# Two neighbouring rows of w_down on each partition, and gate/up columns in runs of 64

## The chip, the cores and the metric

The kernel runs on one core of one Trainium2 chip. The metric is the device time of one execution in microseconds; the number given for a kernel is the median of several runs. A percentage is always of that time.

## The reference, cut to what matters

The program is one decoder block: a mixing part (gated DeltaNet heads and causal pooling, then an output projection) and a mixture of 32 experts, of which each of the 512 tokens uses 4. Only the experts' part matters here:

```python
def expert_block(args):
    e, tok, wt = args
    xb = xt[tok]
    gu = xb @ w_gate_up[e] + b_gate_up[e]              # w_gate_up[e]: (1024, 2048)
    gate = jnp.minimum(gu[:, :D_EXPERT], SWIGLU_LIMIT)
    up = jnp.clip(gu[:, D_EXPERT:], -SWIGLU_LIMIT, SWIGLU_LIMIT)
    act = (up + 1.0) * gate * jax.nn.sigmoid(SWIGLU_ALPHA * gate)
    yb = act @ w_down[e] + b_down[e]                   # w_down[e]: (1024, 1024)
    return yb * wt.astype(yb.dtype)[:, None]
```

All weights are float32 in HBM. Over the 32 experts w_gate_up holds 256 MB and w_down 128 MB, and each byte of them is loaded once.

## The kernel before, in words

The mixing part and the routing run first, in about the first 300 us of the profile. Then the experts are visited one after the other, each with one or more blocks of 32 token slots (`SLOTS`).

The weights come in units of 1 MB. An expert has 12 units (`NU`): 8 gate/up units (`NGU`) and 4 down units. `ring` holds 20 units (`RING`), each 8 KB on each of the 128 partitions. `unit_src` (L293) and `unit_dst` (L300) name the two sides of a unit's transfer. A gate/up unit is 128 rows of w_gate_up, one row of 8 KB on each partition. A down unit is 256 rows of w_down of 4 KB each; partition p takes row p and row 128 + p of the unit, so each partition gets two separate runs of 4 KB.

SyncE's queue issues all of these transfers (`load_unit`, L367). In `refill`, a unit's slot is loaded again once TensorE has used it in the last block of its expert (`w_used`), and once the unit four places ahead of it in the order has landed (`AHEAD`, the wait at L449). So at most four units are under way at a time.

TensorE works in four column groups of 32 (`q`): group q takes a quarter of the output columns and writes PSUM partitions 32q to 32q + 31. For one block it does, in this order:

- the gate/up biases (`gate_up_bias`, L1884);
- 8 gate/up units for each of two halves of the columns (`gate_up_unit`, L1892); the second half runs `LAG` = 4 units behind the first;
- the gathering of the next block's tokens (`gather`, L1858) and its slot numbers (L1867);
- the down bias (L1935) and the 4 down units (`down`, L1944), whose third unit is the first that waits for the second half of the activations (`actt_ok`).

Two more down passes of the first blocks are at L1924.

The function `quarter` (L231) says which columns group q takes of a unit, a half at a time: for gate and for up, four runs of 32 columns, 128 apart. So after the sum, partition 32q + slot holds the columns 128j + 32q + i of its half (j = 0 to 3, i = 0 to 31).

VectorE applies the clamps (`swiglu_half`, L1286 and L1287, which read PSUM and write `gc` and `uc` in `cat`), multiplies (L1290, L1293), and turns blocks of 32 by 32 (L1294) into `actT`, whose partition 32q + i then holds hidden unit 128c + 32q + i for chunk c. That is row 32q + i of chunk c of w_down, which the down matmul takes from the ring. ScalarE computes the sigmoid (L835) and the weighted output (L843), and GpSimd scatters the rows of a block to HBM (L596). VectorE's transpose of the gathered tokens is L1256.

Of the kernel before, what the change touches and what calls it, by code (L numbers as in the profile page):

```python
# [16 lines left out]
ALU, ACT, AX = mybir.AluOpType, mybir.ActivationFunctionType, mybir.AxisListType  # L17

P = 128
# [13 lines left out]
SLOTS = 32  # L33
# [6 lines left out]
LIMIT, ALPHA = 7.0, 1.702  # L40
# [4 lines left out]
UNIT = 2 * D  # L45
NGU = KD
# [7 lines left out]
def moe_block(nc, x, attn_norm_w, w_in, conv_w, a_log, dt_bias, dn_norm_w, pool_w, pool_scale, w_out,  # L54
# [3 lines left out]
    with ctx:  # L58
        def sb(name, shape, dt=F32):
            return ctx.enter_context(nc.sbuf_tensor(name, shape, dt))  # L60

        def sem(name):
            return ctx.enter_context(nc.semaphore(name))


        ring = sb("ring", [P, RING * UNIT])
# [44 lines left out]
        def early(*dims, dt=F32):  # L111
# [88 lines left out]
        selu = sb("selu", [96, SLOTS], BF16)  # L200
        seld = sb("seld", [96, SLOTS], BF16)
        xgT = cat[:, 2304:2560]
        gc, sg, uc, act_, actT = [cat[:, a:a + 256].rearrange("p (n c) -> p n c", n=2)
                                  for a in (2560, 2816, 3072, 3328, 3584)]
# [14 lines left out]
        ps = ctx.enter_context(nc.psum_tensor("ps", [P, 8, 512], F32))  # L219
# [10 lines left out]

        def quarter(v, q, half):  # L231

            return v.rearrange("p s (j r) -> p s j r", r=P)[:, :, 4 * half:4 * half + 4, SLOTS * q:SLOTS * (q + 1)]

        def bc(v, n, at):

# [35 lines left out]
        gub_used, w_used, gc_ok, uc_step, sg_ok, act_ok, actt_ok, dnb_used, ys_ok, scattered, rowi_ok = [sem(n) for n in (  # L272
            "gub_used", "w_used", "gc_ok", "uc_step", "sg_ok", "act_ok", "actt_ok", "dnb_used", "ys_ok",
            "scattered", "rowi_ok")]
# [18 lines left out]
        def unit_src(e, u):  # L293

            if u < NGU:
                return w_gate_up[0, bass.ds(e, 1), u * P:(u + 1) * P, :].rearrange("a p c -> (a p) c")
            c = 2 * (u - NGU)
            return w_down[0, bass.ds(e, 1), c * P:(c + 2) * P, :].rearrange("a (c p) n -> p (a c) n", c=2)

        def unit_dst(slot, u):  # L300
            v = ring[:, slot * UNIT:(slot + 1) * UNIT]
            return v if u < NGU else v.rearrange("p (c n) -> p c n", c=2)

        def slot_of(j, u):

# [39 lines left out]
        def _(sp):  # L345
# [20 lines left out]
            def load_unit(e, u, slot):  # L366
                sp.dma_start(unit_dst(slot, u), unit_src(e, u)).then_inc(slot_in[slot], 16)  # L367
# [501 lines left out]
        def _(dve):  # L869
            V = nc.vector  # L870
            link = chain(dve, dve_step)

            def step(ins, s, count):

                ins.then_inc(s, 1)
                dve.wait_ge(s, count)
# [67 lines left out]
            for hh in range(2):  # L944
                r = slice(CH * hh, CH * (hh + 1))
# [40 lines left out]
            for hh in range(2):  # L986
                r = slice(CH * hh, CH * (hh + 1))
# [291 lines left out]
            def swiglu_half(g, half, done, b, to=actT, told=actt_ok, by=1):  # L1279

                n = 2 * g + half
                if half == 0:
                    dve.wait_ge(gu_half, g + 1)
                else:
                    dve.wait_ge(w_used, done)
                V.tensor_scalar(gc[:, half], ps[:, b, 0:P], LIMIT, None, ALU.min).then_inc(gc_ok, 1)  # L1286
                step(V.tensor_scalar(uc[:, half], ps[:, b, P:2 * P], -LIMIT, LIMIT, ALU.max, ALU.min),  # L1287
                     uc_step, n * 2 + 1)
                dve.wait_ge(gc_ok, n + 1)
                step(V.scalar_tensor_tensor(out=uc[:, half], in0=uc[:, half], scalar=1.0, in1=gc[:, half], op0=ALU.add,  # L1290
                                            op1=ALU.mult), uc_step, n * 2 + 2)
                dve.wait_ge(sg_ok, n + 1)
                step(V.tensor_tensor(act_[:, half], uc[:, half], sg[:, half], ALU.mult), act_ok, n + 1)  # L1293
                V.transpose(to[:, half], act_[:, half]).then_inc(told, by)  # L1294
# [71 lines left out]
            link(V.tensor_copy(tab[0:1, E + 1:USED], ps[0:1, 6, 0:2 * P]))  # L1366
            step(V.tensor_scalar(tab[0:1, USED:VISIT], nbf[0:1, 2, :], float(NU), float(-NU), ALU.mult, ALU.add), tab_ok, 1)
            swiglu_half(0, 0, None, gu_bank(0), actT_first[0])
            rows_T(3)
            swiglu_half(0, 1, NU, gu_bank(1), actT_first[0], by=3)  # L1370
            swiglu_half(1, 0, None, 4, actT_first[1], told=act_side)
            for i in range(2):
                slots_of_first(i)
# [52 lines left out]
        def _(pe):  # L1426
# [263 lines left out]
            for n in range(NCH):  # L1690
                for hh in range(2):
                    last = mm(ps[rows(hh), 7, 4 * n:4 * n + 4], ba_part[:, CH * n:CH * (n + 1)], S4[:, hh:2 * H:2],
                              start=True, stop=True)
# [44 lines left out]
            for n in range(NCH):  # L1738
                for hp in range(2):
                    for hh in range(2):  # L1740
                        c = 2 * n + hp
# [35 lines left out]
            for n in range(1, 6):  # L1777
                m, lo = (NQKV + H + 1) + (n - 1) // 2, 4 * ((n - 1) % 2)
# [26 lines left out]
            for b in range(TB - 1):  # L1805
                n = 2 * b + 2
# [64 lines left out]
            def landed(e, u):  # L1871
                slot, turn = slot_of(e, u)
                pe.wait_ge(slot_in[slot], (turn + 1) * 16)
                return ring[:, slot * UNIT:(slot + 1) * UNIT].rearrange("p (s c) -> p s c", s=2)

            def gate_up_bias(g, banks):

                bias = bias3[:, 0:2 * D].rearrange("p (s c) -> p s c", s=2)
                pe.wait_ge(xgt_ok, g + 1)
                if not isinstance(g, int):  # L1880
                    pe.wait_ge(actt_ok, 2 * g)
                for half in range(2):
                    for q in range(Q):
                        last = mm(ps[SLOTS * q:SLOTS * (q + 1), banks[half], 0:2 * P].rearrange(  # L1884
                            "p (s j i) -> p s j i", s=2, j=4), selu[:, :], quarter(bias, q, half), start=True, stop=False)
                last.then_inc(gub_used, 1)

            def gate_up_unit(e, u, half, banks, x, skip):

                w = landed(e, u)  # L1890
                for q in range(Q):
                    last = mm(ps[SLOTS * q:SLOTS * (q + 1), banks[half], 0:2 * P].rearrange(  # L1892
                        "p (s j i) -> p s j i", s=2, j=4), x[:, SLOTS * u:SLOTS * (u + 1)],
                        quarter(w, q, half), start=False, stop=u == NGU - 1)
                if half:
                    last.then_inc(w_used, 1 + (skip if u == NGU - 1 else 0))
                elif u == NGU - 1:
                    last.then_inc(gu_half, 1)

            def gate_up(e, banks, x=xgT, skip=0, between={}):  # L1900

                for u in range(NGU + LAG):
                    if u < NGU:
                        gate_up_unit(e, u, 0, banks, x, skip)
                    if u >= LAG:
                        gate_up_unit(e, u - LAG, 1, banks, x, skip)
                    for work in between.get(u, ()):
                        work()
# [40 lines left out]
            def expert_block(g, e):  # L1949

                gate_up_bias(g, (gu_bank(0), gu_bank(1)))
                gate_up(e, (gu_bank(0), gu_bank(1)))
                gather(g + 2, g + 1)
                numbers(g + 1)
                down(g, e)

            def numbers_first():
# [6 lines left out]
            pe.wait_ge(bias_home, 2 * 16)  # L1964
            pe.wait_ge(sel_step, 1)
            gate_up_bias(0, (gu_bank(0), gu_bank(1)))
            gate_up(0, (gu_bank(0), gu_bank(1)), skip=NU - NGU, between={2: [lambda: gather(2, 1)]})
            pe.wait_ge(first_ok, 1)
            gate_up_bias(1, (4, 5))
            gate_up(0, (4, 5), x=xgT_1, skip=NU - NGU, between={  # L1970
                1: [counts_spread],
# [16 lines left out]
            for k in range(TOPK):  # L1988
                for half in range(2):
                    mm(ps[:, 4 + half, :], ident_late, pairs_in[:, TB - 1, bass.ds(k * D + half * 512, 512)], start=k == 0,  # L1990
                       stop=False)
# [30 lines left out]
```

## Time and profile before

| | |
|---|---|
| median of 3 runs | 1319.78 us (1319.22 to 1320.02) |
| profiled execution, its span | 1318.7 us |
| TensorE matmul busy | 1266.5 us, 96% |
| TensorE weight load busy | 745.6 us, 57% |
| VectorE busy | 516.0 us, 39% |
| ScalarE, GpSimd busy | 191.2 us and 162.9 us |
| moved by DMA | 455.73 MB, of it read from HBM 432.53 MB |
| transfers ring<-in_w_down_dram | 128 of 1024 KB |
| transfers ring<-in_w_gate_up_dram | 256 of 1024 KB |

The span goes from the first to the last instruction of the profiled execution. The page states no other time of that execution; the median of the runs is 1.1 us above its span. "PE" is TensorE, "PEld" its weight loads, "DVE" VectorE, "ACT" ScalarE, "POOL" GpSimd and "SPq" SyncE's queue. Busy shares are averages over a program whose parts have different limits, so the sections that follow read the stretches one by one. A DMA share a little above 1 comes of packets that overlap.

### The profile page before, as it was taken

How to read it: one execution, taken by the hardware profiler on the slowest of the kernel's cores; microseconds unless marked ns; L12 is line 12 of the kernel's file. 1: busy time of each engine (PE TensorE's matmuls, PEld its weight loads, DVE VectorE, ACT ScalarE, POOL GpSimd, SP SyncE). 2: the span in 40 equal slices, each digit the busy share in tenths (PEclk: the TensorE clock that was granted, in tenths of full speed). 3: DMA queues.
4: the chain of work that ended last, by engine and by line, in shares of the span. 5: the costliest groups of instructions: out<-in, count | busy, mean ns of one | idle time of the engine just before them, and what ended most of it. 6: DMA issues, size and time to landing. Idle time of an engine off the chain costs nothing.

```text
span 1318.7 us, 52720 instructions
## 1 busy us (share of the span) xinstructions
PE 1266.5 (96%) x21837; PEld 745.6 (57%) x21837; DVE 516.0 (39%) x1734; ACT 191.2 (14%) x439; POOL 162.9 (12%) x267
## 2 busy tenths in 40 slices
PE   8999999999999999999999999999999999988885
PEld 4545655445565665565565665656656655645552
DVE  6554223347243343343343333333433433422237
ACT  3431123332000000000000000000000000000002
POOL 4100430122101001011011011011011010100111
PEclk9999999999999999999999999999999999999998
DMA  7453131509999999999999999999999999999997
GB/s 235 140 188 125 33 130 51 219 33 374 414 395 410 417 415 416 411 416 416 418 408 416 409 418 414 417 412 417 413 410 417 414 416 407 417 418 417 419 422 286
DMA packets 96888, 455.73 MB, mean 346 GB/s; under 512 B 11057, under 2 KB 23018, under 8 KB 63498
## 3 DMA queue, kind: packets, MB, share of 16 engines
q1 hardware_dynamic: 92784, 445.69, 83.9%
q0 software_dynamic: 3888, 8.40, 1.7%
q8 instruction: 86, 1.41, 0.4%
q14 instruction: 24, 0.20, 0.0%
q10 hardware_dynamic: 106, 0.04, 0.0%
HBM read 432.53 MB, written 23.27 MB: 346 GB/s over the span
## 4 chain that ended last, share of the span: by engine, by line
PE 57%; DMA 39%; DVE 2%; issue 1%; POOL 0%; SPq 0%; DVEq 0%; ACT 0%; POOLq 0%; ACTq 0%
DMA ring<-in_w_gate_up_dram 22%; PE ps L1892 20%; DMA ring<-in_w_down_dram 16%; PE ps L1468 11%; PE ps L1944 9%; PE ps L1488 4%; PE ps L1858 3%; PE ps L1529 2%; DMA x_rows_dram<-cat,rowi 1%; PE ps L1884 1%; PE ps L1522 1%; PE ps L1924 1%; PE ps L1935 1%; PE ps L1430 0%; DMA ring<-x_rows_dram 0%
## 5 line engine op out<-in xcount | busy, mean ns | idle before, releaser
L1892 PE MATMUL ps<-ring,cat 128*32 128x256 f32 x9856 | 553.6, 381 | 11.1 <-DMA ring<-in_w_gate_up_dram 10.9
L1892 PEld LDWEIGHTS ps<-ring,cat 128*32 128x32 f32 x9856 | 304.2, 110 | 229.9 <-DMA ring<-in_w_gate_up_dram 14.7
L1944 PE MATMUL ps<-ring,cat 128*32 128x256 f32 x4800 | 276.1, 379 | 13.3 <-DMA ring<-in_w_down_dram 13.1
L1944 PEld LDWEIGHTS ps<-ring,cat 128*32 128x32 f32 x4800 | 142.1, 110 | 119.1 <-DMA ring<-in_w_down_dram 19.1
L1468 PE MATMUL ps<-hbuf,ring 128*128 128x512 f32 x320 | 147.7, 607 | 1.7 <-DVE hbuf L917 1.7
L1262 DVE TENSOR_REDUCE wslot<-ps 128x2 f32<-128x6 f32 x75 | 12.3, 164 | 318.7 <-ACT cat L843 317.1
L596 POOL DMA_INDIRECT pair_rows_dram<-cat,rowi x73 | 72.8, 998 | 445.3 <-ACT cat L843 445.3
L835 ACT ACTIVATE cat<-cat 128x128 f32<-128x128 f32 x154 | 47.7, 310 | 529.6 <-DVE cat L1286 529.6
L1858 PE MATMUL ps<-hbuf,cat 128*32 128x256 bf16 x2432 | 104.9, 273 | 1.1 <-DVE cat L1386 1.1
L1286 DVE TENSOR_SCALAR cat<-ps 128x128 f32<-128x128 f32 x154 | 44.7, 291 | 135.9 <-PE ps L1892 135.8
L1468 PEld LDWEIGHTS ps<-hbuf,ring 128*128 128x128 f32 x320 | 58.8, 191 | 68.4 <-issue 66.7
L843 ACT ACTIVATE cat<-ps,wslot 128x256 f32<-128x256 f32 x75 | 35.6, 475 | 368.3 <-PE ps L1944 362.1
L1858 PE MATMUL ps<-aux,cat 128*32 128x256 bf16 x1216 | 87.2, 273 | 0.0
L1858 PEld LDWEIGHTS ps<-hbuf,cat 128*32 128x32 bf16 x2432 | 66.6, 97 | 17.2 <-DVE cat L1386 1.6
L592 POOL TENSOR_TENSOR rowi<-rowj,qcol 128x1 int32<-128x1 int32 x75 | 16.0, 213 | 417.6 <-DMA pair_rows_dram<-cat,rowi 389.6
L1381 DVE COPY selu<-E 96x32 bf16 x75 | 13.3, 178 | 124.5 <-issue 124.5
L1488 PE MATMUL ps<-ring,cat 128*128 128x512 f32 x128 | 58.5, 600 | 2.3 <-DVE ring L1177 1.4
L1386 DVE TENSOR_TENSOR cat<-iotaf,rank 128x512 bf16 x75 | 51.9, 692 | 12.0 <-DVE gie L1382 12.0
L1294 DVE STREAM_TRANSPOSE cat<-cat 128x128 f32<-128x128 f32 x154 | 48.0, 312 | 5.3
L1293 DVE TENSOR_TENSOR cat<-cat 128x128 f32<-128x128 f32 x154 | 45.1, 293 | 5.2
L1290 DVE SCALAR_TENSOR_TENSOR cat<-cat 128x128 f32<-128x128 f32 x154 | 45.0, 292 | 5.3
L1287 DVE TENSOR_SCALAR cat<-ps 128x128 f32<-128x128 f32 x154 | 43.1, 280 | 0.0
(363 smaller groups left out, 818.7 us busy)
## 6 DMA issues: line engine op xcount, KB each, us to landing
ring<-in_w_gate_up_dram SPq DMA_DIRECT2D x256, 1024.0 KB, 10.0
ring<-in_w_down_dram SPq DMA_DIRECT2D x128, 1024.0 KB, 10.0
ring<-in_w_in_dram SPq DMA_DIRECT2D x10, 1024.0 KB, 6.3
pair_rows_dram<-cat SPq DMA_DIRECT2D x4, 2048.0 KB, 11.0
ring<-pair_rows_dram SPq DMA_DIRECT2D x4, 2048.0 KB, 20.6
ring<-in_w_out_dram SPq DMA_DIRECT2D x1, 4096.0 KB, 12.7
ring<-in_x_dram SPq DMA_DIRECT2D x4, 512.0 KB, 5.3
x_rows_dram<-ring SPq DMA_DIRECT2D x2, 1024.0 KB, 10.5
```

The lines of the kernel that those rows point to most:

```text
L596: G.indirect_dma_start(out=into, out_offset=bass.IndirectOffsetOnAxis(ap=rowi[:, 0:1], axis=0), in_=ys, in_offset=None, bounds_check=limit ...
L835: A(sg[:, half], gc[:, half], ACT.Sigmoid, scale=ALPHA).then_inc(sg_ok, 1)
L1286: V.tensor_scalar(gc[:, half], ps[:, b, 0:P], LIMIT, None, ALU.min).then_inc(gc_ok, 1)
L1290: step(V.scalar_tensor_tensor(out=uc[:, half], in0=uc[:, half], scalar=1.0, in1=gc[:, half], op0=ALU.add, op1=ALU.mult), uc_step, n * 2 + 2)
L1293: step(V.tensor_tensor(act_[:, half], uc[:, half], sg[:, half], ALU.mult), act_ok, n + 1)
L1294: V.transpose(to[:, half], act_[:, half]).then_inc(told, by)
L1386: step(V.tensor_tensor(hot[:, :, :, :], slots, mine, ALU.is_equal), hot_ok, count)
L1468: last = mm(bank(m % 2), win[:, piece % 3, k, m % 2 * P:(m % 2 + 1) * P], hT[:, k, :], start=k == 0, stop=k == KD - 1)
L1488: last = mm(bank(n % 2), catT[:, k, b * P:(b + 1) * P], wout[:, k, 512 * half:512 * (half + 1)], start=i == 0, stop=i == KD - 1)
L1858: last = mm(ps[SLOTS * q:SLOTS * (q + 1), 2, 0:QD].rearrange("p (j i) -> p j i", i=SLOTS), hot[:, b, 0, :], rows, start=b == 0 and n == 0, ...
L1892: last = mm(ps[SLOTS * q:SLOTS * (q + 1), banks[half], 0:2 * P].rearrange("p (s j i) -> p s j i", s=2, j=4), x[:, SLOTS * u:SLOTS * (u + 1 ...
L1944: last = mm(ps[SLOTS * q:SLOTS * (q + 1), 1, 0:QD], actT[:, c // 4, SLOTS * (c % 4):SLOTS * (c % 4 + 1)], w[:, i, q * QD:(q + 1) * QD], st ...
```

## The change

A down unit's partition p now takes rows 2p and 2p + 1 of the unit's 256 rows. They are neighbours in HBM, and so one run of 8 KB. The hidden unit that lies on a partition has to follow: chunk c (0 or 1) of a unit now holds the rows 2p + c. For that, `quarter` gives group q runs of 64 columns, 256 apart, and VectorE's first two operations read each run of 64 in the order even, odd. The sums are the same, in another order. The numbers of instructions, of transfers and of bytes do not change.

```diff
         def quarter(v, q, half):
 
-            return v.rearrange("p s (j r) -> p s j r", r=P)[:, :, 4 * half:4 * half + 4, SLOTS * q:SLOTS * (q + 1)]
+            pairs = v.rearrange("p s (m r) -> p s m r", r=2 * P)
+            return pairs[:, :, 2 * half:2 * half + 2, 2 * SLOTS * q:2 * SLOTS * (q + 1)]
+
+        def in_order(v):
+
+            return v.rearrange("p (m i c) -> p m c i", m=2, c=2)
+
+        def chunked_half(v):
+
+            return v.rearrange("p (m c i) -> p m c i", m=2, c=2)
...
-            c = 2 * (u - NGU)
-            return w_down[0, bass.ds(e, 1), c * P:(c + 2) * P, :].rearrange("a (c p) n -> p (a c) n", c=2)
+            r = 2 * P * (u - NGU)
+            return w_down[0, bass.ds(e, 1), r:r + 2 * P, :].rearrange("a (p c) n -> (a p) (c n)", c=2)
 
         def unit_dst(slot, u):
-            v = ring[:, slot * UNIT:(slot + 1) * UNIT]
-            return v if u < NGU else v.rearrange("p (c n) -> p c n", c=2)
+            return ring[:, slot * UNIT:(slot + 1) * UNIT]
...
-                V.tensor_scalar(gc[:, half], ps[:, b, 0:P], LIMIT, None, ALU.min).then_inc(gc_ok, 1)
-                step(V.tensor_scalar(uc[:, half], ps[:, b, P:2 * P], -LIMIT, LIMIT, ALU.max, ALU.min),
+                V.tensor_scalar(chunked_half(gc[:, half]), in_order(ps[:, b, 0:P]), LIMIT, None, ALU.min).then_inc(gc_ok, 1)
+                step(V.tensor_scalar(chunked_half(uc[:, half]), in_order(ps[:, b, P:2 * P]), -LIMIT, LIMIT, ALU.max, ALU.min),
                      uc_step, n * 2 + 1)
...
                         last = mm(ps[SLOTS * q:SLOTS * (q + 1), banks[half], 0:2 * P].rearrange(
-                            "p (s j i) -> p s j i", s=2, j=4), selu[:, :], quarter(bias, q, half), start=True, stop=False)
+                            "p (s m r) -> p s m r", s=2, m=2), selu[:, :], quarter(bias, q, half), start=True, stop=False)
...
                     last = mm(ps[SLOTS * q:SLOTS * (q + 1), banks[half], 0:2 * P].rearrange(
-                        "p (s j i) -> p s j i", s=2, j=4), x[:, SLOTS * u:SLOTS * (u + 1)],
+                        "p (s m r) -> p s m r", s=2, m=2), x[:, SLOTS * u:SLOTS * (u + 1)],
                         quarter(w, q, half), start=False, stop=u == NGU - 1)
```

## Rows read from the trace of the kernel before

**Rows 1.** The page: busy tenths in 40 slices of the span, clock, DMA and its rate.

```profile
PE   8999999999999999999999999999999999988885
PEclk9999999999999999999999999999999999999998
DMA  7453131509999999999999999999999999999997
GB/s 235 140 188 125 33 130 51 219 33 374 414 395 410 417 415 416 411 416 416 418 408 416 409 418 414 417 412 417 413 410 417 414 416 407 417 418 417 419 422 286
```

**Rows 2.** Windows: stretch, length, busy us (x instructions), granted clock, DMA share, GB/s.

```profile
380.00:1135.00 755.00, 748.60 (x15548) 452.94 (x15544) 280.81 (x1091) 66.47 (x182) 72.67 (x122) 1.00 1.01 414
1135.00:1280.00 145.00, 127.42 (x2496) 75.12 (x2488) 45.83 (x176) 10.47 (x29) 11.55 (x21) 0.96 1.02 418
```

**Rows 3.** Waits of PE, 366 to 1135 us: total us, times, longest.

```profile
PE ps L1944 <- DMA ring<-in_w_down_dram: 6.4, 8, 1.3
```

**Rows 4.** The same view, 1135 to 1280 us.

```profile
PE ps L1892 <- DMA ring<-in_w_gate_up_dram: 10.9, 8, 2.8
PE ps L1944 <- DMA ring<-in_w_down_dram: 6.7, 5, 1.4
```

**Rows 5.** Waits of SyncE's queue over the whole span.

```profile
SPq L449 <- DMA ring<-in_w_gate_up_dram: 358.3, 206, 3.2
SPq L449 <- DMA ring<-in_w_down_dram: 240.6, 120, 3.5
...
SPq L367 <- PE ps L1892: 54.6, 38, 6.4
```

**Rows 6.** The chain that ended last, 290 us to the end: start, us, what.

```profile
by line: DMA ring<-in_w_gate_up_dram 27.6%; PE ps L1892 25.8%; DMA ring<-in_w_down_dram 20.2%; PE ps L1944 11.4%; PE ps L1858 4.2%; DMA x_rows_dram<-cat,rowi 1.6%; issue 1.1%; PE ps L1884 0.9%; PE ps L1924 0.7%; PE ps L1935 0.7%; DMA ring<-
...
865.37 9.96 DMA ring<-in_w_down_dram
...
906.78 1.07 PE ps L1944 x16
908.07 6.91 PE ps L1892 x128
...
916.70 3.46 PE ps L1944 x64
...
1134.96 10.02 DMA ring<-in_w_gate_up_dram
...
1269.62 9.91 DMA ring<-in_w_down_dram
1279.58 1.11 PE ps L1944 x16
```

**Rows 7.** DMA view: 5 us stretches of 4 KB packets, from 460 and from 1175.

```profile
DMA packets 531, 2.04 MB, mean 409 GB/s; under 512 B 32, under 2 KB 32, under 8 KB 531
...
DMA packets 550, 2.06 MB, mean 412 GB/s; under 512 B 47, under 2 KB 47, under 8 KB 549
```

**Rows 8.** The same view: stretches of 8 KB packets, from 445 and from 1250.

```profile
DMA packets 286, 2.09 MB, mean 418 GB/s; under 512 B 32, under 2 KB 32, under 8 KB 32
...
DMA packets 289, 2.11 MB, mean 421 GB/s; under 512 B 32, under 2 KB 32, under 8 KB 32
```

**Rows 9.** Timeline of one block: start us, us, engine, line, operation.

```profile
801.98 0.31 DVE L1294 STREAM_TRANSPOSE cat<-cat 128x128 f32<-128x128 f32 x1
...
802.89 0.29 DVE L1286 TENSOR_SCALAR cat<-ps 128x128 f32<-128x128 f32 x1 [0.60 <-PE ps L1892]
...
803.10 0.28 DVE L1287 TENSOR_SCALAR cat<-ps 128x128 f32<-128x128 f32 x1
...
804.07 0.31 DVE L1294 STREAM_TRANSPOSE cat<-cat 128x128 f32<-128x128 f32 x1
...
804.36 3.63 PE L1944 MATMUL ps<-ring,cat 128*32 128x256 f32 x64
```

**Rows 10.** The two lines' matmuls: duration ns min/median/max, first and last start.

```profile
L1892 PE MATMUL ps<-ring,cat x9856: 377/379/634, 307.3 to 1287.4; 128*32 128x256 f32 x198
...
L1944 PE MATMUL ps<-ring,cat x4800: 377/379/404, 336.8 to 1292.6; 128*32 128x256 f32 x192
```

## The prediction

> **What bounds the kernel now.** I read the page's slices first [rows 1]. Up to about slice 8 (some 300 us) the DMA engines are mostly idle and TensorE is busy: that is the mixing part, and no down unit is waited for there. From slice 9 on both are full: TensorE at nine tenths or more until slice 35, the DMA engines to slice 38, at 407 to 419 GB/s once started. Two resources are full at once, so busy shares can't say which of them sets the end. The waits can.
>
> The windows split that part in two [rows 2]. From 380 to 1135 us matmuls are busy for 748.6 of 755 us, and PE's waits for weights are 6.4 us in 8 places [rows 3]. From 1135 to 1280 us they are busy for only 127.4 of 145 us, and PE waits 10.9 + 6.7 us for weights [rows 4]. The other side agrees: SyncE's queue, which issues the units, waits at L449 for an earlier unit to land 326 times, 599 us in all, against 54.6 us for TensorE to free a slot [rows 5]. So the transfer stream rarely stands still, and where TensorE does stand, it is for this stream.
>
> The chain of waits shows how the two alternate [rows 6]. A stretch of transfers starts when TensorE frees a slot (865.37), runs through units at the pace of the stream, and ends where a down matmul has waited for the last of them (906.78). Then the chain goes through TensorE until the next such point. After 1134.96 it is transfers alone up to 1279.53. Of the 1029 us from 290 us to the end, 27.6% + 20.2% = 47.8%, or 492 us, is time of weight units; the rest is TensorE and the end of the program. Only a faster stream in these 492 us can move the end.
>
> **The change part by part.**
>
> *The down transfers.* 128 down units move the same 1 MB each, now as 128 runs of 8 KB in place of 256 of 4 KB. This is exactly the shape of a gate/up unit, so the trace of before has the price. I looked at 5 us stretches in which nearly only one kind moves. In 11 stretches of 4 KB packets the rate was 406 to 412 GB/s with a mean of 409.5 [rows 7]; in 17 stretches of 8 KB packets it was 415 to 426 with a mean of 419.8 [rows 8]. The stretches include such scatters of a block's rows as fell into them. A unit of 1.0486 MB thus takes 2.561 us as a down unit and 2.498 us as a gate/up unit: 0.063 us less per down unit.
>
> How many of them count? Four units under way land in 9.96 to 10.02 us, plus some 0.17 us until the next issue in the chain: 2.55 us a unit [rows 6]. The last stretch, 1134.96 to 1279.53, is 144.6 us, 57 units, 19 of them down units: 19 x 0.063 = 1.2 us. The stretches before 1135 are 492 - 142 = 350 us (the 142 are the transfers' own part of the last stretch), 137 units, 46 of them down: 46 x 0.063 = 2.9 us. They lie in 8 stretches of 22 to 103 us, so each brings 0.2 to 0.85 us, and each ends in a wait of PE of up to 1.3 us [rows 3]; together 2.9 of 6.4 us, so the transfers stay the last to arrive at nearly all of these points. The other 63 down units are hidden by TensorE and bring nothing. Sum: 4.1 us off.
>
> The bounds of this term: if the rate difference belonged to the tensor and not to the packet, 0. If all 128 units counted, 8.1 us. I take 4.1.
>
> The Trainium skill ("DMA: Bandwidth & Descriptors", section "Why small descriptors are slow") prices a packet's fixed overhead at about 3 cycles beside one cycle per 32 B. As an estimate from that page, a 4 KB packet costs 131 cycles and an 8 KB one 259, so the smaller packet loses 1.2%, against the 2.5% that the rates show. By that rule alone a down unit would gain 0.029 us and the sum would be 1.9 us. The two disagree by half; I go by the rows.
>
> *SyncE.* The same number of issues. The issue of a down unit lasts no longer than a few tenths of a microsecond and lies beside three other units under way, so it costs nothing either way; if it did show, it could only be in the 0.17 us between links.
>
> *TensorE.* L1892 reads the ring in 4 runs of 64 columns in place of 8 runs of 32; L1944 already reads one run of 256. Both have a median of 379 ns [rows 10], and on the chain 128 of the one take 6.91 us and 64 of the other 3.46 us [rows 6]: 54 ns each. The length of a run is free between 32 and 256, so 64 is free too. 0 us. The bounds: if L1892 took its minimum of 377 ns throughout, 2 ns in 379 of 553.6 us would be 2.9 us less; a like amount more is the other end.
>
> *VectorE.* L1286 and L1287 read PSUM with a step of two elements. No row of before shows such a read. Nearest are the operations themselves, 0.29 and 0.28 us [rows 9]. From below, nothing changes; from above, I take that each element costs double: 0.57 us more per half. The cover: the second half's activations are turned at 804.07 + 0.31 = 804.38, and the first matmul that needs them is the third down unit, half way through the 3.63 us that start at 804.36, at 806.2. The slack is 1.8 us. The first half is turned at 802.29 for matmuls at 804.36, a slack of 2.1 us. While VectorE works, TensorE gathers the next tokens, so even the doubled read is hidden. Value 0. Without the cover it would cost up to 75 x 0.57 = 43 us.
>
> [...]
>
> Against the profiled execution's span: 1318.7 - 4.1 = 1314.6 us. The median of the runs is 1.1 us above the span, so I forecast 1315.7 us.
>
> **The rivals.**
>
> A. *The stream gains, but TensorE takes it back before 1135.* There PE is busy 99.2% of the time [rows 2]; if the eight waits come from how slots are freed and not from the rate, only the last stretch counts: 1.2 us, 1318.6. For it: PE's waits there are under 1% of the stretch. Against it: each of them ends in a transfer, and the chain of transfers before it is unbroken for 22 us or more [rows 6].
>
> B. *The packet's overhead is smaller than the rates say*, because part of the difference is not of the packet (HBM pages, other traffic in the stretches). With half the difference, 2.0 us, 1317.8. This is also where the skill's rule comes out. Against it: the two groups of stretches don't overlap (412 at most, 415 at least).
>
> C. *Nothing*: w_down is slower to read for its place in HBM, and 8 KB runs go at 410 too. 0 us, 1319.8. Nothing in the trace excludes it, since in the expert part all 4 KB weight packets are of w_down.
>
> D. *All down units count*, because the stretches now join and PE's waits vanish: up to 8.1 us, 1311.7. Against it: PE's own work is 748.6 us of 755 before 1135.
>
> E. *Slower: the strided PSUM read makes the activations late.* Its place is the wait at the third down unit. It decides once a half's chain on VectorE grows by more than 1.8 us, i.e. once the two reads cost over four times what they do (0.57 us to 2.4 us). From there each further 0.1 us costs up to 75 x 0.1 = 7.5 us; at five times, 0.5 us beyond the slack, where TensorE sets the pace, that is some 30 us: 1345 to 1350. Against it: nothing in the rows has such a factor.
>
> **How the numbers follow.** A change smaller than about 0.2%, or 2.6 us, can't be told from none. Chances: the forecast 55%; A 10%; B 13%; C 12%; D 5%; E and other ways of slower 5%. The predicted time is that of the likeliest, 1315.7. The forecast's own width is about 1.5 us either way, from the spread of the rates (+-0.015 us a unit) and from TensorE's 2 ns, so a small part of it lies inside 0.2%. Range 1312.8 to 1319.6: it takes in A and B and part of D, and leaves out half of C, E and the far end of D. Faster by over 0.2% (below 1317.1): nearly all of the forecast, D and a little of B, 0.60. Within 0.2%: A, C, most of B and the rest of the forecast, 0.33. Slower: 0.07.
>
> **What would show it.** The DMA packets fall by 32,768, from 96,888 to about 64,100, and stretches of down units run at 418 to 421 GB/s, the packets all of 8 KB. If they stay near 410, C holds. PE's 6.4 us of waits from 366 to 1135 fall to about 3.5, and the last down matmul after the unbroken transfers starts near 1275.5 in place of 1279.6. If PE's waits fall and SyncE's wait for TensorE (54.6 us) grows by as much while the end stays, A holds. L1892 keeps its median of 379 ns. L1286 and L1287 between 0.28 and 0.6 us leave no wait of PE at L1944 for VectorE. A time above 1320, or below 1312, would make the prediction wrong in its mechanism; 1317 to 1319 would mean a mis-sized rate.

## The result and the profile after

The changed kernel takes 1310.14 us, the median of 4 runs (1308.55 to 1312.88), against 1319.9 us for the kernel before (4 runs, 1319.22 to 1320.5). The ratio is 0.9929 with a 95% interval of 0.9915 to 0.9943, so by the ratio the change saves 9.4 us, between 7.5 and 11.2. I had forecast 4.1 us and a range down to 1312.8. The direction was right; the size was not.

The page's slices after answer to [rows 1]:

```profile
PE   8999999999999999999999999999999999989885
PEclk9999999999999999999999999999999999999999
DMA  7453131509999999999999999999999999999997
GB/s 237 140 188 129 34 133 48 222 33 372 416 402 415 421 414 422 415 421 416 420 417 421 413 421 415 421 410 421 416 417 422 417 420 416 420 421 421 421 424 277
DMA packets 80504, 455.73 MB, mean 348 GB/s; under 512 B 11057, under 2 KB 23018, under 8 KB 30730
```

The picture is the same, with TensorE and the DMA engines full from slice 9 on, but the rate of the stream of weights is higher. It now reaches 420 to 422 in most of the slices that stood at 415 to 418. The bytes moved are the same, 455.73 MB. The packets under 8 KB fell by 32,768, to 30,730.

The windows of the two stretches, in the columns of [rows 2]:

```profile
380.00:1135.00 755.00, 754.61 (x15676) 458.99 (x15672) 283.18 (x1098) 66.64 (x183) 72.43 (x122) 1.00 1.01 418
1135.00:1280.00 145.00, 127.84 (x2504) 74.09 (x2496) 46.15 (x180) 10.93 (x30) 12.81 (x21) 0.95 1.01 421
```

In the same 755 us the stream now moves 418 GB/s in place of 414, and TensorE gets through 15,676 matmuls in place of 15,548. PE's waits for weights, first from 366 to 1135 us and then from 1135 to 1270 us, answer to [rows 3, 4]:

```profile
PE ps L1952 <- DMA ring<-in_w_down_dram: 0.3, 1, 0.3
...
PE ps L1952 <- DMA ring<-in_w_down_dram: 12.1, 8, 2.8
PE ps L1900 <- DMA ring<-in_w_gate_up_dram: 4.9, 4, 1.7
```

The 6.4 us in the first stretch went to 0.3, not to the 3.5 that I expected. SyncE's queue still waits mostly for landings (the first two rows of [rows 5] had 358.3 and 240.6 us):

```profile
SPq L457 <- DMA ring<-in_w_gate_up_dram: 356.2, 206, 3.1
SPq L457 <- DMA ring<-in_w_down_dram: 236.1, 120, 4.1
...
SPq L375 <- PE ps L1900: 59.9, 39, 5.8
```

Pieces of the chain that ended last, beside [rows 6]:

```profile
302.86 1.45 PE ps L1866 x48
...
1258.64 10.05 DMA ring<-in_w_down_dram
1268.73 1.98 PE ps L1952 x16
```

The last down unit is waited for until 1268.73 in place of 1279.58 us: 10.9 us earlier. Of these, 2.0 us were there before any expert's work: the first gather starts at 302.86, in the kernel before at 304.90. That part belongs mostly to the profiled execution of before, not to the change. TensorE's granted clock there was 0.83 of full in a stretch in which it was 1.00 after. These windows show it, first before and then after (10 us at 0.83 are 1.7 us of work at full clock lost):

```profile
120.00:130.00 10.00, 10.00 (x151) 6.44 (x148) 3.72 (x6) 1.50 (x3) 0.00 (x0) 0.83 0.31 104
```

```profile
120.00:130.00 10.00, 10.00 (x144) 6.53 (x143) 4.47 (x8) 1.83 (x3) 0.00 (x0) 1.00 0.27 93
```

The 0.83 is a mean of the clock's two levels, 2.4 and 1.2 GHz, over the window. So the experts' part itself is 8.8 us shorter, while the spans differ by 10.2 us. The matmuls (compare [rows 10]) and VectorE's reads of PSUM did not change; of the latter, the first row is of before:

```profile
L1286 DVE TENSOR_SCALAR cat<-ps x154: 250/291/293, 322.9 to 1287.8; 128x128 f32<-128x128 f32 x154
...
L1900 PE MATMUL ps<-ring,cat x9856: 377/379/634, 305.2 to 1278.0; 128*32 128x256 f32 x198
L1294 DVE TENSOR_SCALAR cat<-ps x154: 251/292/294, 320.4 to 1278.4; 128x128 f32<-128x128 f32 x154
```

### The profile page after: what moved, and what is told of

The parts are those of the page before. It is cut to its first block, busy times and chain, and to the rows that moved or that the text cites. A ratio compares the mean times of both kernels' runs of the same rounds, so it can differ in the third digit from the quotient of the medians.

```text
span 1308.5 us, 52719 instructions
## 1 busy us (share of the span) xinstructions
PE 1263.3 (97%) x21836; PEld 744.7 (57%) x21837; DVE 515.7 (39%) x1734; ACT 190.9 (15%) x439; POOL 162.7 (12%) x267
## 2 busy tenths in 40 slices
DMA packets 80504, 455.73 MB, mean 348 GB/s; under 512 B 11057, under 2 KB 23018, under 8 KB 30730
## 4 chain that ended last, share of the span: by engine, by line
DMA 52%; PE 43%; DVE 2%; issue 1%; ACT 1%; SPq 0%; DVEq 0%; POOL 0%; POOLq 0%; ACTq 0%
DMA ring<-in_w_gate_up_dram 32%; DMA ring<-in_w_down_dram 18%; PE ps L1900 12%; PE ps L1476 11%; PE ps L1952 6%; PE ps L1496 4%; PE ps L1866 2%; PE ps L1537 2%; DMA x_rows_dram<-cat,rowi 1%; PE ps L1530 1%; PE ps L1932 1%; DMA ring<-x_rows_dram 0%; PE ps L1892 0%; DVE ring L1429 0%; PE ps L1622 0%
## 5 line engine op out<-in xcount | busy, mean ns | idle before, releaser
L1900 PE MATMUL ps<-ring,cat 128*32 128x256 f32 x9856 | 550.1, 380 | 5.0 <-DMA ring<-in_w_gate_up_dram 4.9
L1900 PEld LDWEIGHTS ps<-ring,cat 128*32 128x32 f32 x9856 | 303.4, 110 | 221.7 <-DMA ring<-in_w_gate_up_dram 7.4
L1952 PE MATMUL ps<-ring,cat 128*32 128x256 f32 x4800 | 278.0, 382 | 12.7 <-DMA ring<-in_w_down_dram 12.4
L1952 PEld LDWEIGHTS ps<-ring,cat 128*32 128x32 f32 x4800 | 143.0, 110 | 118.2 <-issue 10.9
```

The source lines that it names most:

```text
L1952: last = mm(ps[SLOTS * q:SLOTS * (q + 1), 1, 0:QD], actT[:, c // 4, SLOTS * (c % 4):SLOTS * (c % 4 + 1)], w[:, i, q * QD:(q + 1) * QD], st ...
```

## The experiments

Two theories at first, both made after the result. Theory S: the stream of weights sets the end all along; every down unit loaded while the DMA engines are full counts with the 0.06 to 0.075 us that the rates show. Theory C keeps the prediction's count (only units in the transfer stretches of the chain) and makes a unit worth twice as much. A third, T, gives part of the gain to TensorE's longer runs. The kernel before was run again beside each of the three groups of four kernels that follow; its medians were 1320.5, 1320.5 and 1320.2 us. Of each edit the lines that matter are shown; "..." stands for what is left out.

### The transfers alone

```diff
-            c = 2 * (u - NGU)
-            return w_down[0, bass.ds(e, 1), c * P:(c + 2) * P, :].rearrange("a (c p) n -> p (a c) n", c=2)
+            r = 2 * P * (u - NGU)
+            return w_down[0, bass.ds(e, 1), r:r + 2 * P, :].rearrange("a (p c) n -> (a p) (c n)", c=2)
...
```

> The kernel before with the new unit_src and unit_dst alone: down units as 128 runs of 8 KB, gate/up columns and VectorE as before (so each down matmul takes rows of w_down that do not match its hidden units; the sums are wrong, the work is the same). Theory S (the stream of weights sets the end all along, each of the 128 down units counts with 0.06 to 0.075 us, whatever TensorE does beside it): the whole effect, about 1310.5 us. Theory C (only down units in the transfer stretches of the chain of before count, and then with 0.12 us or more each): the whole effect too, about 1310.5 us. Theory T (part of it comes from TensorE's longer runs of columns): 1312 to 1318 us.

Measured: 1311.48 us, ratio 0.9936 (0.9922 to 0.9950), 8.5 us faster than before (6.6 to 10.3): the whole effect, as far as the intervals can tell. That is just outside what T expected; the next kernel decides on T.

### The columns alone

```diff
-            r = 2 * P * (u - NGU)
-            return w_down[0, bass.ds(e, 1), r:r + 2 * P, :].rearrange("a (p c) n -> (a p) (c n)", c=2)
+            c = 2 * (u - NGU)
+            return w_down[0, bass.ds(e, 1), c * P:(c + 2) * P, :].rearrange("a (c p) n -> p (a c) n", c=2)
...
```

> The changed kernel with the old unit_src and unit_dst: down units in two runs of 4 KB each, but gate/up columns in runs of 64 and VectorE's reads of PSUM with a step of two (rows and hidden units do not match; the sums are wrong, the work is the same). Theories S and C: 1319.8 us, no change, with L1286 and L1287 at 0.28 to 0.29 us. Theory T: 1312 to 1318 us, with a median of the gate/up matmuls below 379 ns.

Measured: 1320.95 us, ratio 1.0005 (0.9996 to 1.0014). One execution of its 12 took 4643 us, for a reason that is not known; it is not in the ratio. The columns and VectorE's stepped read cost nothing and bring nothing that could be measured (between 1.8 us lost and 0.5 us won), and T falls.

### The hidden visits, and the others

```diff
+            HIDDEN = (0, 1, 8, 9, 10, 12, 14, 15, 22, 23, 24, 26)
...
+                wide = visit in HIDDEN
```

> The kernel before, with 8 KB runs only in the down units of 12 of the 32 visits (0, 1, 8, 9, 10, 12, 14, 15, 22, 23, 24, 26): those whose down units were under way in stretches that the chain of before gives to TensorE (sums wrong there, work the same). Some 40 of these 48 units fall in the part in which the DMA engines are full. Theory S: 40 x 0.07 = 2.8 us faster, about 1317.0 us. Theory C: nothing, 1319.8 us, since TensorE hides them.

```diff
+                wide = visit not in HIDDEN
```

> The complement of the run before it: 8 KB runs in the down units of the other 20 visits, 80 units, most of them in the transfer stretches of the chain of before (sums wrong there, work the same). Theory S: 80 x 0.07 = 5.6 us faster, about 1314.2 us. Theory C: all of the effect, 9.5 us faster, about 1310.3 us.

The visits were sorted by the chain of before. The down units of visit 8, for example, are issued from 549.9 us on, where the chain runs through TensorE from 533 to 627 us; those of visit 18 from 888.4 us on, within the chain's transfers from 865 to 907 us.

Measured: the 12 visits that the chain gave to TensorE 1317.18 us, ratio 0.9974 (0.9962 to 0.9985), 3.4 us faster (2.0 to 5.0); the other 20 visits 1314.43 us, ratio 0.9957 (0.9943 to 0.9971), 5.7 us faster (3.8 to 7.5). Together 9.1 us, as much as the whole change. The expectation counted 40 units for the first. It should be 44: visit 1's four are issued from 330 us on, where the stream already moves 414 GB/s [rows 1], and only visit 0's are loaded earlier. A unit is worth 3.4 / 44 = 0.077 us in the one and 5.7 / 80 = 0.071 us in the other, the same within their intervals. Theory C, and with it the prediction's count, is refuted: "hidden" units bring their full share.

### Gate/up units in 4 KB runs as well

```diff
-                return w_gate_up[0, bass.ds(e, 1), u * P:(u + 1) * P, :].rearrange("a p c -> (a p) c")
+                return w_gate_up[0, bass.ds(e, 1), u * P:(u + 1) * P, :].rearrange("a (c q) (h n) -> (a q h) c n", c=2, h=2)
...
```

> The kernel before, with every gate/up unit too in two runs of 4 KB on each partition (chunks p and 128 + p of the unit's 256 chunks of 4 KB, so the sums are wrong; bytes, instructions and waits are the same). The suspected cost is taken three times instead of once. Theory S (the stream of weights sets the end all along, a unit in 4 KB runs costs 0.06 to 0.075 us more): of the 256 units some 245 are loaded while the DMA engines are full, 245 x 0.069 = 17 us slower, about 1337 us. Theory P (the price belongs to the tensor w_down or its place in HBM, not to the run's length): 1320 us.

Measured: 1336.8 us, ratio 1.0115 (1.0100 to 1.0131), 15.2 us slower (13.2 to 17.3): 0.062 us for each of 245 units. Its packets and its window:

```profile
DMA packets 129656, 455.73 MB, mean 341 GB/s; under 512 B 11057, under 2 KB 23018, under 8 KB 129034
```

```profile
380.00:1135.00 755.00, 737.90 (x15264) 445.70 (x15260) 275.99 (x1072) 65.37 (x179) 69.98 (x119) 1.00 1.02 407
```

The price does not belong to w_down: with every weight packet at 4 KB the same stretch moves 407 GB/s, with a third of the units so 414, with none 418.

### Neighbouring rows, but still 4 KB runs

```diff
+            v = w_down[0, bass.ds(e, 1), r:r + 2 * P, :].rearrange("a (p c) n -> p (a c) n", c=2)
+            return bass.AP(tensor=v.tensor, offset=v.offset, ap=[[2 * D, P], [D - 64, 2], [1, D]])
```

> The kernel before with down units from neighbouring rows as in the change, but still in two runs of 4 KB: the second run starts 256 B before the first one ends, so that the two cannot be one run (a row's last 256 B are read twice and the sums are wrong; bytes and instructions are the same as before). It separates the length of a run from the distance between a partition's two runs (512 KB before, next to nothing here). Theory L (length): packets of 4 KB, no gain, about 1320 us. Theory N (neighbourhood in HBM): the gain of the change stays, about 1311 us.

Measured: 1322.0 us, ratio 1.0012 (1.0003 to 1.0021). Nothing is gained, 1.6 us are lost. With a partition's two runs side by side in HBM and the packets still at 4 KB, the stream is where it was:

```profile
DMA packets 96889, 455.75 MB, mean 345 GB/s; under 512 B 11057, under 2 KB 23018, under 8 KB 63498
```

```profile
380.00:1135.00 755.00, 747.41 (x15476) 454.45 (x15472) 279.29 (x1085) 66.10 (x181) 71.69 (x121) 1.00 1.01 413
```

It is the length of the run, not the neighbourhood. What the 1.6 us (0.4 to 2.8) are stays open.

### Less work for TensorE in the kernel before

```diff
-                    for n in range(3):
+                    for n in range(3 if landing else 2):
...
```

> The kernel before with one of the three terms of each block's gather left out in the loops (the tokens lose their lowest part; 16 matmuls fewer per block, 75 blocks x 0.44 us = 33 us less work of TensorE; transfers untouched). Theory S: the stream sets the end all along and TensorE's waits for weights grow by what it saves: 1318 to 1320 us. Theory C (the chain alternates, and its parts on TensorE, some 419 of 769 us before 1135 or 34 blocks, are what the end waits for): 34 x 0.44 = 15 us faster, about 1305 us.

Measured: 1319.41 us, ratio 0.9987 (0.9974 to 1.0000), at most 3.4 us and most likely 1.7 us faster. TensorE's work did fall: its window has 727.16 us of busy matmuls where before had 748.60 [rows 2]. Most of the saving came back as waits. PE's waits for weights over the whole experts' part (the second fence, 366 to 1270 us) are 32.9 + 12.7 = 45.6 us in place of 6.4 + 10.9 + 6.7 = 24.0 [rows 3, 4]:

```profile
380.00:1135.00 755.00, 727.16 (x14480) 425.59 (x14472) 279.89 (x1087) 66.10 (x181) 73.46 (x121) 0.99 1.01 413
```

```profile
PE ps L1944 <- DMA ring<-in_w_down_dram: 32.9, 29, 1.7
PE ps L1892 <- DMA ring<-in_w_gate_up_dram: 12.7, 8, 2.5
```

This is the plainest test of how the chain was read. It gave more than half of the time before 1135 us to TensorE, and by that reading 15 of the 33 us taken off TensorE should have shown. At most 3.4 did.

### Half of the down bytes in the changed kernel

```diff
-            def load_unit(e, u, slot):
-                sp.dma_start(unit_dst(slot, u), unit_src(e, u)).then_inc(slot_in[slot], 16)
+            def load_unit(e, u, slot, part=UNIT):
+                sp.dma_start(unit_dst(slot, u)[:, 0:part], unit_src(e, u)[:, 0:part]).then_inc(slot_in[slot], 16)
...
-                    load_unit(following[n // NU - e], n % NU, n % RING)
+                    load_unit(following[n // NU - e], n % NU, n % RING, UNIT if n % NU < NGU else D)
```

> The changed kernel with the refills of down units (all but those of the first 20 units of the order) loading the first 4 KB of each partition only (the second row of each pair is left from what was in the slot; sums wrong; TensorE's work is the same). The stream is 61 MB shorter, 146 us at 418 GB/s, so TensorE must set the end. It shows what TensorE alone allows: the 17.3 us that PE waits for weights in the changed kernel go, 1310 - 17 = 1293 us. If the changed kernel had much more to gain from its stream, it would come out below 1285 us.

Measured: 1289.2 us, ratio 0.9766 (0.9742 to 0.9790) to the kernel before, some 4 us below the expected 1293. The expectation's 61 MB were a slip: the trace has 390.72 MB in place of 455.73, so 65 MB less, some 155 us at 418 GB/s. With that much less of transfers the program is only some 21 us shorter than the changed kernel. PE no longer waits for weights anywhere, and where it stood for them in the changed kernel it is now busy throughout:

```profile
1135.00:1245.00 110.00, 110.00 (x2296) 66.58 (x2292) 41.76 (x162) 9.82 (x27) 11.15 (x20) 1.00 1.01 402
```

So 1289 us is what TensorE's work and the rest of the program allow with this order of work. The stream stands some 21 us above that in the changed kernel and some 31 us in the kernel before.

### Runs of 16 KB, and more units under way

Theory L follows from the runs above: a packet has a fixed cost. From 16 packets to 8 per engine and unit the gain was 0.062 to 0.069 us, so some 8 ns a packet; from 8 to 4 packets it should be half of that, 0.033 us. The packets' own durations agree. In the trace of before, between 1140 and 1260 us, a packet of 4 KB takes 160 ns at the median, one of 8 KB 312 ns: two of the first take 8 ns more than one of the second. The three kernels with pairs compute the reference in full.

```diff
+            if two:
+                return rows.rearrange("a (p c) n -> (a p) (c n)", c=4)
...
```

> One step further in the same direction, on the changed kernel: two down units come as one transfer of 2 MB with four neighbouring rows (16 KB) on each partition, gate/up columns are taken in runs of 128 and VectorE reads PSUM with a step of four; the first visit's four down units still come singly. Theory L (a fixed cost per packet, 16 packets per engine at 4 KB against 8 at 8 KB for 0.066 us, so 8 ns a packet): 4 packets per engine and MB save another 0.033 us a unit, 124 units x 0.033 = 4.1 us below the changed kernel, about 1306.5 us. Rival M (a run is cut into packets of 8 KB at most): no gain, 1310.5 us, or some us slower by the coarser landings.

```diff
+                if two:
+                    return rows.rearrange("a (p c) n -> (a p) (c n)", c=2)
...
+                            rows = h2p[n][:, b, :].rearrange("p (m q i c) -> p q m c i", m=4, q=Q, c=2)[:, q]
...
```

> The kernel of the run before it, with the gate/up units in pairs too: partition p holds rows 2p and 2p + 1 of 256 rows as one run of 16 KB, and the gather takes the tokens' features in the matching order (a step of two in its moving operand); the first 20 units still come singly. 364 units in pairs. Theory L: 364 x 0.033 = 12 us below the changed kernel, about 1298.5 us, where TensorE alone would allow some 1289 us. Rival M: 1310.5 us or slower. If the stepped moving operand slows the gather, its 273 ns grow and TensorE takes part of the gain back.

```diff
-AHEAD = 4
+AHEAD = 6
```

> The kernel of the run before it with three pairs under way (AHEAD 6) in place of two. If two pairs at a time leave the DMA engines short for a moment at each landing, this is 1 to 4 us faster than the run before it; if the stream is even already, the same within 1 us.

> The changed kernel with six units of 1 MB under way (AHEAD 6) in place of four, nothing else. Theory S as measured (the stream runs at the packets' own pace, 418 to 421 GB/s): no change, 1310.5 us within 1 us. If the depth limits the stream, 2 us or more faster.

Measured, as ratios to the kernel before: down units in pairs 1327.01 us, 1.0049 (1.0025 to 1.0074); all in pairs 1330.04 us, 1.0082 (1.0063 to 1.0101); all in pairs and three under way 1319.33 us, 0.9993 (0.9984 to 1.0002); the changed kernel with six single units under way 1313.06 us, 0.9953 (0.9941 to 0.9965). None beats the change, and both numbers that I had written for 16 KB (1306.5 and 1298.5) are missed by 20 us and more. The third pair under way brings 10.7 us, where I had expected at most 4. More depth brings nothing to single units, as theory S has it; with 1313.06 us it came out some 2 us above the expected 1310.5, and the two intervals (0.9915 to 0.9943 for the change, 0.9941 to 0.9965 here) hardly meet, so it may cost a little. Rival M of the expectations, that a run is cut into packets of 8 KB at most, is out: the kernel with all in pairs and three under way has 23,894 packets of 16 KB. One of them takes 612 ns at the median, 12 ns less than two of 8 KB.

The windows say where the time goes. First the kernel with pairs and three under way, an even stretch, its last stretch, and the 10 us from 740 and from 800; then the kernel with pairs and two under way over its last stretch; then the changed kernel over the same even stretch and over its slowest 10 us between 380 and 1130:

```profile
750.00:790.00 40.00, 40.00 (x824) 24.07 (x820) 14.90 (x58) 3.28 (x9) 4.52 (x7) 1.00 1.01 427
...
1135.00:1280.00 145.00, 124.75 (x2544) 76.81 (x2536) 46.46 (x179) 10.47 (x29) 12.31 (x22) 1.00 1.01 427
...
740.00:750.00 10.00, 10.00 (x220) 6.10 (x216) 4.03 (x16) 1.09 (x3) 0.19 (x1) 1.00 0.90 356
...
800.00:810.00 10.00, 10.00 (x216) 6.05 (x212) 4.10 (x14) 0.62 (x2) 1.04 (x2) 1.00 0.91 352
```

```profile
1135.00:1280.00 145.00, 129.81 (x2548) 79.15 (x2544) 45.94 (x178) 10.94 (x30) 11.72 (x20) 0.96 1.00 415
```

```profile
750.00:790.00 40.00, 40.00 (x836) 24.12 (x832) 13.93 (x54) 3.67 (x10) 3.55 (x6) 1.00 1.01 421
...
850.00:860.00 10.00, 10.00 (x216) 6.07 (x208) 3.98 (x16) 1.09 (x3) 1.17 (x2) 1.00 0.95 383
```

Where the stream runs evenly and three pairs are under way, longer packets are faster again: 427 against 421 GB/s, 1.4%, just what theory L says (0.033 of 2.49 us is 1.3%). Six single units under way, the same depth in bytes, stay at 421 there, so this is not the depth. Two things take the gain back.

The first is a hole about every 60 us, in which the DMA engines of the pair kernel with three under way are busy only 0.9 of the time. It is deeper there (352 and 356 GB/s) than with four single units (383) or with six (383). How long SyncE's queue waits for TensorE to free slots does not explain this: from 380 to 1135 us it is 125.9 us with three pairs and 153.2 us with six single units, 50.6 us with four. A likely cause is that a pair's refill needs two used slots, so that the stream can ask only later; this is argued, and no kernel tested it apart. The kernel before has such holes too, 375 GB/s in its slowest 10 us, so the stream is full nearly all of the time, not quite all.

The second shows with two pairs under way: even its last stretch, in which the queue waits for landings and never for TensorE, moves only 415 GB/s, against 427 with three pairs. Two such transfers under way are too few here; by what mechanism was not settled.

## Why the prediction was wrong

**What bounds the kernel.** "Only a faster stream in these 492 us can move the end" is the sentence that failed. The views were read rightly, the conclusion was not: the stream counts in all of the time in which the DMA engines are full. The down units of the 12 visits in its other stretches brought 3.4 us, and 33 us less of TensorE's work brought at most 3.4. The chain went from a transfer to TensorE wherever a unit was issued only once TensorE had freed its slot, and I took that as a stretch in which TensorE set the pace. It only set when the transfer was *issued*. With three other units queued on the same engines, a late issue changes next to nothing. The trace of before shows it in the waits for slots and in the times from issue to landing of the units, 380 to 1135 us:

```profile
SPq L367 <- PE ps L1892: 44.6, 33, 3.6
...
DMA to landing us min/median/max: 6.5/10.0/11.8
```

A unit issued on time lands after 10.0 us, because three are ahead of it. One issued late, after one of the waits of up to 3.6 us, lands after 6.5 us: at the same moment. The trace of after holds every unit's issue and shows it unit by unit. From the landing of the unit four places ahead to the unit's own landing it takes 10.3 us on average in the same stretch, for the 262 units issued within 0.6 us of it and for the 12 issued 3 to 4.6 us after it alike. The DMA share of 1.01 in [rows 2] had said so at a glance, and so had the 599 against 54.6 us of [rows 5], which I quoted and then did not use.

**How many of them count.** This is the step that failed, the term with which that sentence enters the sum. I counted 46 + 19 = 65 down units and held the other 63 to be hidden by TensorE; all of some 124 count (31 visits of 4). With the price of 0.063 us this gives 7.8 us, inside the measured 7.5 to 11.2 us but at its low end; with the 0.069 us of the transfers alone it is 8.6 us. This was rival D, "all down units count", at 1311.7 us, to which I gave 5%. The two halves of the visits (3.4 and 5.7 us) show it directly.

**PE's waits as a cap.** I held the 6.4 us of PE's waits before 1135 [rows 3] to be what could be won there, and argued against D with TensorE's 748.6 of 755 us. Those waits don't bound the gain. Before 1135 they did shrink by about that much, 6.1 us, and TensorE then had no pause left there (754.61 of 755 us); the rest of the gain came after. TensorE has some 21 us to spare by the end (the kernel with half of the down bytes), spends most of it waiting after 1135 us (17.0 us), and may fall behind in the middle without much harm, as long as the ring still frees slots in time.

**The price of a unit.** 0.063 us, from stretches of one packet size [rows 7, 8]. Right: 8.5 / 124 = 0.069 us in the kernel with the transfers alone, 0.062 us in the one with three times the dose. The estimate from the Trainium skill ("DMA: Bandwidth & Descriptors", section "Why small descriptors are slow") was 0.029 us; the runs show more than twice that. The kind of cost, a fixed one per packet, agrees with what it states. Rival B (half the price) and rival C (the tensor's place) fall with the kernels with 4 KB gate/up runs and with neighbouring rows.

**TensorE and VectorE.** Right. L1892, now L1900, has a median of 379 ns as in [rows 10]; the stepped read of PSUM takes 292 ns at the median, 291 before, so nothing had to be hidden, and rival E had no ground. The Trainium skill ("SBUF — State Buffer", section "Door 1: the DMA port swizzle") says that a non-contiguous access pattern in PSUM slows down matmuls. It does not say so of VectorE, and VectorE's reads here show nothing of the kind: with a step of two elements, and in the 16 KB kernels of four, the median stayed at 292 ns.

**Signs that I named.** Packets under 8 KB fell by 32,768. I wrote the same fall for all packets, which was a slip: 128 units x (256 - 128) are 16,384, and that is how far the total fell, to 80,504. Rates of 418 to 421 were right. PE's 6.4 us went to 0.3, not 3.5. The last down matmul starts at 1268.7, not 1275.5. A time below 1312 was to be the sign that the mechanism was wrong, and it was the sign that the count was.

**Rival A**, that TensorE takes the gain back before 1135, is refuted by the 12 hidden visits, and from the other side by the kernel with less work for TensorE.

## What to carry to other kernels

Here a queue of transfers was four deep and its engines full in nearly every window, and the stream set the time, though the chain of waits passed through TensorE for half of the way. In such a case look at the time from issue to landing before giving a piece of the chain to whoever released an issue. Make each partition's run as long as the layout allows within one transfer, and pay for it by permuting what the other operands hold, which cost nothing here. But be wary of buying the next doubling with coarser transfers: the packets' gain was there in the even stretches, and the kernels with pairs lost more elsewhere.

## What the runs showed of the hardware

- A 1 MB load over 128 partitions from HBM costs 0.06 to 0.07 us more in packets of 4 KB than of 8 KB, with four such loads under way: about 8 ns a packet on each of 16 engines. The packets themselves take 160 ns at 4 KB, 312 at 8 KB and 612 at 16 KB. The stretch from 380 to 1135 us moves 407 GB/s with all weights at 4 KB, 414 with a third of them so, 418 with none; even stretches at 16 KB, with three loads of 2 MB under way, move 427 GB/s.
- With four loads of 1 MB under way, a load issued 3 to 4.6 us late landed when it would have landed anyway, on average 10.3 us after the landing of the one four places ahead.
- Two loads of 2 MB under way moved 415 GB/s in a stretch in which three moved 427 (runs of 16 KB).
- The distance in HBM between a partition's two 4 KB runs, 512 KB or almost none, made no gain (ratio 1.0012).
- VectorE's TENSOR_SCALAR reads PSUM float32 with a step of two or four elements as fast as without one (291 and 292 ns at the median for 128 x 128).
- TensorE's float32 matmul of 256 moving columns has a median of 379 ns whether these columns lie in runs of 32, 64, 128 or 256.
